# Expert weights all split in two, one pair's low part on GpSimd, experts 1 to 3 read ahead, and the merged branches laid out by token tile

### What does this kernel compute?

```python
merged = jax.nn.sigmoid(gate_pool) * y_pool + jax.nn.sigmoid(gate_conv) * y_conv
x = x + merged @ p['w_out']
x = x + hier_moe(rmsnorm(x, p['g_ffn']), ...)
...
for g in range(N_EXPERT_GROUPS):
    cg = combine * (g_top == g).astype(jnp.float32)[:, None]
    a = jnp.einsum('td,edf->tef', hf, w_gate[g])
    b = jnp.einsum('td,edf->tef', hf, w_up[g])
    act = (jax.nn.silu(a) * b) * cg[..., None]
    y = y + jnp.einsum('tef,efd->td', act, w_down[g]).astype(jnp.float32)
```

### Which lines change?

1. The merged branches are stored by token tile (all chunks' high parts, then all low parts, of one tile) in place of two arrays of the whole length; the last chunk's signals follow tile borders.
2. All eight chunks of gate and up are split (`WHOLE = 0`, four pairs). VectorE subtracts three pairs, GpSimd the fourth (`last_lo`), in its program between a gather and a scatter.
3. TensorE signals each pair of chunks, and ScalarE and VectorE prepare the first two pairs of expert `it+2` at the end of step `it`.
4. The weights of experts 1 and 2 are read in the second half of the output projection, those of expert 3 when it ends.

```diff
-PAIRS = 3
-WHOLE = KD - 2 * PAIRS
+WHOLE = 0
+PIECES = [slice(c, min(c + 2, KD)) for c in range(WHOLE, KD, 2)]
+PAIRS = len(PIECES)
+AHEAD = 2
...
+            EARLY_LOADS = {2: ((0, 0),), 3: ((0, 1),), 4: ((0, 2), (1, 0)), 5: ((1, 1),), 6: ((1, 2),),
+                           7: ((2, 0),), 8: ((2, 1),)}
...
+                    for e, part in EARLY_LOADS[t]:
+                        sp.wait_ge(s_o, TILES + 3 * e)
+                        load(e, 0, e, part)
             h2_store(TILES - 2)
+            load(2, 0, 2, 2)
             h2_store(TILES - 1)
             sp.wait_ge(s_o, 2 * TILES)
-            load(1, 1, 1)
+            for part in range(3):
+                load(WB - 1, 0, WB - 1, part)
...
+            def last_lo(it, u):
+
+                pool.wait_ge(s_gh, (it + 1) * PAIRS)
+                pool.tensor_tensor(wgu_lo[u][:, :, PIECES[-1], :], wgu[u][:, :, PIECES[-1], :],
+                                   wgu_hi[-1][:].bitcast(F32), ALU.subtract).then_inc(s_gl3, 1)
...
             def ahead(p, i, u):
 
                 gather(p, i + 1, u)
+                last_lo(p * GE + i * WB + u + 1, (u + 1) % WB)
                 scatter(p, i, u)
...
             def m_hi(j):
                 act.wait_ge(s_madd, 3 * (j + 1))
-                act.activation(h_hi[:, j, :], M[:, j, :], ACT.Copy).then_inc(s_mhi, 1)
+                act.activation(m_parts[:, 0, j], by_tile(j, 0, TILES - 1), ACT.Copy)
+                act.activation(m_parts_end[:, 0, j], M[:, j, FULL:T], ACT.Copy).then_inc(s_mhi, 1)
...
-                act.activation(XT[:, :, 0:CAP], ps[:, 0, :].rearrange("p (c t) -> p c t", c=4)[:, 0:WHOLE, 0:CAP], ACT.Copy)
                 act.activation(XT_hi[:, :, 0:CAP], split_chunks(), ACT.Copy).then_inc(s_xtA, 1)
...
@@ VectorE, step
                 if not last(i, u):
-                    gate_lo(it + 1, nu, 0)
                     x_turned(it + 1)
-                    gate_lo(it + 1, nu, 1)
+                    for j in range(AHEAD, PAIRS - 1):
+                        gate_lo(it + 1, nu, j)
...
+                if not ending(i, u):
+                    for j in range(AHEAD):
+                        gate_lo(it + 2, (u + 2) % WB, j)
...
@@ TensorE, step
-                for c in range(WHOLE):
-                    pe.matmul(both, XT[:, c, :], wgu[u][:, :, c, :], start=(c == 0), stop=False)
                 pe.wait_ge(s_xtD, it + 1)
                 for j in range(PAIRS):
-                    pe.wait_ge(s_gl, it * PAIRS + j + 1)
-                    for k in range(2):
-                        c = WHOLE + 2 * j + k
+                    if j < PAIRS - 1:
+                        pe.wait_ge(s_gl, it * (PAIRS - 1) + j + 1)
+                    else:
+                        pe.wait_ge(s_gl3, it + 1)
+                    for k, c in enumerate(range(PIECES[j].start, PIECES[j].stop)):
```

More of the change, by code:

```diff
@@ L90, in build @@
         h_lo = hT[:, HT:2 * HT].rearrange("p (k t) -> p k t", k=KD)
+        FULL = (TILES - 1) * P
+        m_parts = hT[:, 0:2 * KD * FULL].rearrange("p (t a k c) -> p a k t c", a=2, k=KD, c=P)
+        m_parts_end = hT[:, 2 * KD * FULL:2 * HT].rearrange("p (a k c) -> p a k c", a=2, k=KD)
         U = at("U", [P, GR, UW], F32, r_m)
@@ L221, in build @@
         Y = [at(f"Y{u}", [P, D], F32, o) for u, o in enumerate((r_uv + 24576, r_uv + 28672, r_s + 4352, r_wo))]
-        XT = at("XT", [P, WHOLE, P], F32, r_yp + 24576)
         XT_hi = at("XT_hi", [P, KD - WHOLE, P], F32R, r_yp + 24576 + WHOLE * P * 4)
@@ L226, in build @@
         wgu_lo = [at(f"wgu_lo{u}", [P, 2, KD, F], F32R, w_off[u]) for u in range(WB)]
-        wgu_hi = [at(f"wgu_hi{j}", [P, 2, 2, F], F32R, (r_w + 4096, r_w + 8192, r_s)[j]) for j in range(PAIRS)]
+        wgu_hi = [at(f"wgu_hi{j}", [P, 2, 2, F], F32R, (r_w + 4096, r_w + 8192, r_s, r_w + 16384)[j])[:, :, 0:PIECES[j].stop - PIECES[j].start]
+                  for j in range(PAIRS)]
         where = at("where", [P, 2, TILES, CAP], BF16, r_yp + 24576)
@@ L249, in build @@
         assert cur[0] <= r_m
-        g_fin_b = at("g_fin_b", [P, D], F32, r_w + 16384)
+        g_fin_b = at("g_fin_b", [P, D], F32, r_h + 61440)
         sq3 = at("sq3", [P, 2, D], F32, r_s)
@@ L345, in build @@
         s_xtD = sem("s_xtD")
-        s_gu = sem("s_gu")
         s_sg = sem("s_sg")
@@ L372, in build @@
         s_gl = sem("s_gl")
+        s_gp = sem("s_gp")
+        s_gl3 = sem("s_gl3")
         s_tact = sem("s_tact")
@@ L413, in last, with ending @@
             return isinstance(i, int) and i == GE // WB - 1 and u == WB - 1
+        def ending(i, u):
+            return isinstance(i, int) and i == GE // WB - 1 and u >= WB - 2
         def runs(c, hist):
@@ L490, in build, with by_tile, m_ready @@
         w_out_v = I["w_out"][0].rearrange("(k p) m -> p k m", p=P)
+        M_TILES = [(0, 2), (2, 5), (5, TILES - 1)]
+        def by_tile(j, a, b):
+            return M[:, j, a * P:b * P].rearrange("p (t c) -> p t c", c=P)
+        def m_ready(t):
+            return KD - 1 + next(c + 1 for c in range(CHUNKS) if t < M_TILES[c][1] or c == CHUNKS - 1)
         TAIL = [TILES - 1] + list(range(TILES - 1))
@@ L500, in act_turned @@
             return ps[:, 2 + u % 2, 0:KF * P].rearrange("p (c t) -> p c t", c=KF)[:, :, 0:CAP]
-        def pair(j):
-            return slice(WHOLE + 2 * j, WHOLE + 2 * j + 2)
         def split_chunks(rows=P):
@@ L508, in build @@
         BIAS, LN_G, LN_B, SCALE = 0, GR, 2 * GR, 3 * GR
-        PREP = 10
+        PREP = 9
         RANK_BANK = (7, 3)
@@ L601, in load @@
             def load(e, it, u, part=None):
-                parts = ((gate_v, wgu[u][:, 0], s_gu), (up_v, wgu[u][:, 1], s_gu), (down_v, wdn[u][:], s_down))
-                for src, dst, s_used in parts if part is None else parts[part:part + 1]:
+                parts = ((gate_v, wgu[u][:, 0], s_gp, PAIRS), (up_v, wgu[u][:, 1], s_gp, PAIRS), (down_v, wdn[u][:], s_down, 1))
+                for src, dst, s_used, each in parts if part is None else parts[part:part + 1]:
                     if part is None:
-                        wait(sp, s_used, it - WB + 1)
+                        wait(sp, s_used, (it - WB + 1) * each)
                     s1 = src[e] if isinstance(e, int) else src[bass.ds(e, 1)].rearrange("a p k f -> (a p) k f")
                     sp.dma_start(dst, s1).then_inc(s_wn[u] if src is down_v else s_wl[u], 16)
+            EARLY_LOADS = {2: ((0, 0),), 3: ((0, 1),), 4: ((0, 2), (1, 0)), 5: ((1, 1),), 6: ((1, 2),),
+                           7: ((2, 0),), 8: ((2, 1),)}
             for n in range(2 * TILES):
@@ L644, in _ @@
                             load(i * WB + u, p * GE + i * WB + u, u)
+            sp.wait_ge(s_tx, n_pass * GE)
+            sp.dma_start(g_fin_b[:], I["g_final"].partition_broadcast(P)).then_inc(s_gfin, 16)
             for u in range(WB):
@@ L743, in one @@
                     gather(p, 0, u)
+                    if u == 0:
+                        last_lo(p * GE, 0)
                 for u in range(WB):
@@ L749, in one @@
                 for u in range(WB):
+                    if not last(GE // WB - 1, u):
+                        last_lo(p * GE + GE - WB + u + 1, u + 1)
                     scatter(p, GE // WB - 1, u)
@@ L916, in _ @@
                 act.wait_ge(s_madd, 3 * (KD - 1) + c + 1)
-                act.activation(h_hi[:, KD - 1, c * CH:(c + 1) * CH], M[:, KD - 1, c * CH:(c + 1) * CH], ACT.Copy).then_inc(s_mhi, 1)
+                a, b = M_TILES[c]
+                op = act.activation(m_parts[:, 0, KD - 1, a:b], by_tile(KD - 1, a, b), ACT.Copy)
+                if c == CHUNKS - 1:
+                    op = act.activation(m_parts_end[:, 0, KD - 1], M[:, KD - 1, FULL:T], ACT.Copy)
+                op.then_inc(s_mhi, 1)
                 if c == 0:
@@ L952, in _, with gate_hi @@
             act.activation(h2[0:LAST, 0, :], h2[0:LAST, 0, :], ACT.Copy, scale=rstd[0:LAST, TILES - 1:TILES]).then_inc(s_h2e, 1)
-            def gate_hi(u, loads, j):
+            def gate_hi(it, u, loads, j):
                 act.wait_ge(s_wl[u], 32 * loads)
-                act.activation(wgu_hi[j][:], wgu[u][:, :, pair(j), :], ACT.Copy).then_inc(s_gh, 1)
+                wait(act, s_gp, (it - 1) * PAIRS + j + 1)
+                act.activation(wgu_hi[j][:], wgu[u][:, :, PIECES[j], :], ACT.Copy).then_inc(s_gh, 1)
             act.wait_ge(s_h2st[1], 16 * (TILES // 2))
@@ L960, in _ @@
             for j in range(PAIRS):
-                gate_hi(0, 1, j)
+                act.wait_ge(s_wl[0], 32)
+                act.activation(wgu_hi[j][:], wgu[0][:, :, PIECES[j], :], ACT.Copy).then_inc(s_gh, 1)
             rows_low(1)
@@ L972, in x_turned @@
                 act.wait_ge(s_tx, it + 1)
-                wait(act, s_gu, it)
-                act.activation(XT[:, :, 0:CAP], ps[:, 0, :].rearrange("p (c t) -> p c t", c=4)[:, 0:WHOLE, 0:CAP], ACT.Copy)
+                wait(act, s_gp, it * PAIRS)
                 act.activation(XT_hi[:, :, 0:CAP], split_chunks(), ACT.Copy).then_inc(s_xtA, 1)
@@ L999, in step @@
```

(64 more changed lines are left out.)

### What did one profiled run look like?

One profiled execution on the slowest core, in us unless ns is written; L12 is line 12 of the kernel. 1 busy time (PEld: TensorE's weight loads), 2 busy tenths in 40 slices (PEclk: granted clock), 3 DMA queues, 4 the chain that ended last, 5 costly groups with the idle time before them and its releaser, 6 DMA issues.

```text
span 965.6 us, 13243 instructions
## 1 busy us (share of the span) xinstructions
PE 940.0 (97%) x5038; PEld 820.1 (85%) x5038; DVE 671.7 (70%) x895; ACT 417.4 (43%) x654; POOL 103.7 (11%) x109
## 2 busy tenths in 40 slices
PE   8999999999999999999999999999999999999984
PEld 7999999999999999999888888677777777677741
DVE  6548878778788835437621358788888887788847
ACT  7512221321111148622301333667676766667724
POOL 0000000000000000000000003232323232232100
PEclk9999999999999999999999999999999999999998
DMA  9020111111112201012511434999999999999558
GB/s 299 8 66 25 46 40 44 39 47 55 34 52 63 72 23 44 23 33 98 161 44 62 181 112 183 316 387 383 363 384 377 366 360 370 372 386 381 189 204 357
DMA packets 73804, 170.15 MB, mean 176 GB/s; under 512 B 10908, under 2 KB 48300, under 8 KB 60402
## 3 DMA queue, kind: packets, MB, share of 16 engines
q1 hardware_dynamic: 64529, 152.05, 44.1%
q0 software_dynamic: 9216, 17.32, 5.6%
HBM read 156.83 MB, written 22.47 MB: 186 GB/s over the span
## 4 chain that ended last, share of the span: by engine, by line
PE 88%; DMA 6%; DVE 3%; ACT 1%; issue 1%; SPq 1%; DVEq 0%; POOLq 0%; ACTq 0%
PE ps L1595 43%; PE ps L1886 12%; PE ps L1792 10%; PE ps L1863 9%; PE ps L1878 5%; DMA wgu<-in_w_up 3%; DMA yy<-YK 2%; PE ps L1841 2%; PE ps L1679 2%; PE ps L1745 1%; PE ps L1618 1%; PE ps L1732 1%; DMA xs<-in_x_prompt 1%; PE ps L1673 1%; PE ps L1849 1%
## 5 line engine op out<-in xcount | busy, mean ns | idle before, releaser
L1595 PE MATMUL ps<-hT,w_hi 128*128 128x352 f32 x1344 | 328.5, 326 | 0.1
L1595 PEld LDWEIGHTS ps<-hT,w_hi 128*128 128x128 f32 x1344 | 235.1, 188 | 1.1 <-DVE hT L1048 0.3
L1595 PE MATMUL ps<-hT,w_lo 128*128 128x352 f32 x672 | 218.0, 324 | 0.0
L1120 DVE SCALAR_TENSOR_TENSOR C<-V,w_dw,C 128x1086 f32<-128x1086 f32 x120 | 154.8, 1345 | 0.3
L1448 DVE TENSOR_TENSOR wgu_lo<-wgu,wgu_hi 128x1024 fp32r<-128x1024 f32 x96 | 117.0, 1221 | 31.0 <-ACT wgu_hi L956 30.8
L1595 PEld LDWEIGHTS ps<-hT,w_lo 128*128 128x128 f32 x672 | 125.9, 187 | 0.0
L956 ACT ACTIVATE wgu_hi<-wgu 128x1024 fp32r<-128x1024 f32 x96 | 101.7, 1062 | 14.0 <-DMA wgu<-in_w_up 14.0
L1792 PE MATMUL ps<-wo_hi,hT 128*128 128x512 f32 x288 | 91.3, 398 | 1.2 <-DVE wo_lo L1198 1.2
L1055 DVE TENSOR_TENSOR w_lo<-w_raw,w_hi 128x1024 fp32r<-128x1024 f32 (+1 forms) x44 | 45.2, 1028 | 66.3 <-ACT w_hi L766 66.3
L1886 PE MATMUL ps<-wgu_hi,XT_hi 128*128 128x512 f32 x192 | 88.1, 459 | 0.0
L1475 DVE TENSOR_TENSOR wdn_lo<-wdn,wdn_hi 128x1024 fp32r<-128x1024 f32 x62 | 73.2, 1222 | 14.9 <-ACT wdn_hi L991 14.9
(11 more groups left out here) (250 smaller groups left out, 1500.2 us busy)
## 6 DMA issues: line engine op xcount, KB each, us to landing
wgu<-in_w_gate SPq DMA_DIRECT2D x32, 1024.0 KB, 17.7
wgu<-in_w_up SPq DMA_DIRECT2D x32, 1024.0 KB, 21.9
wdn<-in_w_down SPq DMA_DIRECT2D x32, 1024.0 KB, 17.4
w_raw<-in_w_in SPq DMA_DIRECT2D x28, 512.0 KB, 3.9
yy<-YK SPq DMA_DIRECT2D x8, 1024.0 KB, 13.0
xs<-in_x_prompt SPq DMA_DIRECT2D x8, 512.0 KB, 7.6
wo_raw<-in_w_out SPq DMA_DIRECT2D x8, 512.0 KB, 5.1
xr<-in_x_prompt SPq DMA_DIRECT2D x16, 256.0 KB, 2.7
```

The costliest lines, as they stand in the source:

```text
L1120: op = dve.scalar_tensor_tensor(out=C[:, g, :], in0=V[:, g, k:k + CWID], scalar=w_dw[:, g, k:k + 1], in1=C[:, g, :], op0=ALU.mult, op1=ALU ...
L1595: op = pe.matmul(ps[:, bank_of(m, c), 0:CH], a[s][:, k, :], r[:, k, c * CH:(c + 1) * CH], start=(k == 0 and q == 0), stop=(k == K - 1 and ...
```

### What were the times without the change?

| what | value |
|---|---|
| time, median of 3 | 966.17 us |
| span of the profiled execution | 965.6 us |
| PE busy | 940.0 us (97%) |
| DVE busy | 671.7 us (70%) |
| ACT busy | 417.4 us (43%) |
| POOL busy | 103.7 us (11%) |
| PE, share of the chain that ended last | 88% |
| mean granted TensorE clock | 0.992 |

### What was expected?

TensorE bound the expert loop before, at 9.75 us a step; GpSimd's late low part would make a step 13.4 us, 3.65 us more for 31 steps: +113 us, less a microsecond or two, giving 1078 us, range 1040 to 1118.

### Did it help?

New time over old: 1.1402, so slower.

The changed kernel takes 1102.72 us (median of 4 runs, 1099.86 to 1105.39), the kernel before 966.63 us beside it: a ratio of 1.1402, 95% interval 1.1379 to 1.1426. It is slower by 14%.

What follows compares the result with a forecast made beforehand.

Steps and rivals of the forecast that it cites:

- The late low part: Expert loop: GpSimd's low part is ready near 8.8 us after gate and up begin, while TensorE wants it at 4.2 us.
- the six last matmuls of gate and up: Expert loop, TensorE after the low part arrives: six matmuls at about 0.233 us each, 1.4 us in all.
- GpSimd's way to the low part: Expert loop: scatter and gather leave GpSimd free 6.0 us after gate and up begin; subtraction takes about 2.5 us; ready near 8.8.
- the forecast's first sum: Expert loop: low part near 8.8 us, six matmuls 1.4 us, rest of step 3.8 us, about 14.0 us a step.
- The subtraction itself: GpSimd in the expert loop: about 2.5 us for 1,024 elements a partition, from a row of 1.28 us for 512.
- VectorE's earlier copy: Expert loop: VectorE, no longer pressed, copies the output sooner, so a step takes 13.4 us, not about 14.0.
- Giving back a microsecond or two: Early reads of experts 1 to 3 and the merged branches' new layout save a microsecond or two, DMA no longer limiting.
- The forecast's way to a faster kernel: Expert loop: low part arrives in time, 31 steps save 0.4 us each, kernel takes 953 us; faster by over 0.2%: 0.07.
- the 0.4 us that were forecast as saved: TensorE in the expert loop: splitting the two plain chunks turns 1.90 us into 1.4 us, saving near 0.4 us a step.

### Why was the prediction right, and where its terms were off?

**The main cause.** GpSimd runs its program in order, and the change put the low part of the fourth weight pair behind a scatter that waits for the down projection, while TensorE wants that low part in the gate and up that follow this same down projection. With the same GpSimd operations and only the low part moved ahead of the scatter, the kernel took 966.85 us and not 1102.72; with that low part made by VectorE and all else as changed, 964.95 us. The kernel before takes 967. That is the whole loss.

**Direction and size.** Forecast were 1078 us, 1040 to 1118; measured 1102.72. The late low part that was forecast is the one measured, and it is the larger of two parts of the loss, each shown by a run. From the kernel with the low part in time to the one with it late, but with extra matmuls that keep TensorE busy while it waits: 966.85 to 1059.24 us, 92 us, or 9.65 to 12.58 us a step, for the lateness. From there to the changed kernel: 43.5 us, or 12.58 to 14.00 us a step, for TensorE's clock, which falls to 1.2 GHz (0.50 granted) for some 2 to 6 us behind nearly every wait of 3.0 to 3.1 us. This second part the forecast did not have.

**The term that was missing** is this clock: the forecast had the six last matmuls of gate and up at 1.4 us, and they took 2.72 us. TensorE had no such waits in the loop of the kernel before, whose windows there are all at 1.00, so they did not show it; its tail, with PE busy 30.65 of 45 us and a granted clock of 0.87 (920 to 965 us), did. The Trainium skill ("TensorE: Matmul & The Clock Gate", section "What's actually happening") says that a gate passes half or all of the clock's pulses by how busy the array has been. This trace agrees in the main: 0.50 behind 26 of the 27 waits of 3.0 to 3.1 us, soon or at once, and 1.00 again once TensorE had worked for a while. Behind the one other wait of that length (it ended at 637.49) the clock stayed full, and why it did is open.

**The term that was too large** is GpSimd's way to the low part: forecast ready 8.8 us after gate and up begin, measured 7.4 us (700.68 to 708.06). The output was copied 0.97 us after that start, where the forecast's first sum took 1.57 from a loop in which VectorE was pressed; the scatter held GpSimd for 1.03 us and not 1.51; and gather and subtraction followed each other without a gap, where the 8.8 us hold some 0.3 beyond the terms named for them (6.0 and 2.5). The subtraction itself, forecast at 2.5 us from a GpSimd row of half its length, took 2.35. That row was called the only one of its kind, but the trace before has a second of the same form at 1.81 us, which would have given 3.6, so that this term came out close was in part luck:

```profile
584.33 1.81 POOL L705 TENSOR_TENSOR h<-x,g_ffn_b 32x512 f32<-32x512 f32 x1 [67.16 <-DMA H<-h]
```

The Trainium skill ("GPSIMD Engine Reference", section "Elementwise — side-by-side cycle accounting") gives about 2.6 cycles per element for two inputs and a clock of 1.2 GHz, an estimate of 2.2 us here; the trace's 2.35 is close to it. Of the 1.4 us between 8.8 and 7.4 the forecast had taken off 0.6 for VectorE's earlier copy (14.0 to 13.4 us a step), which is just what the copy gave. So 0.8 us too much stood against some 1.4 us for the clock that was missing, and that the two errors partly cancelled is luck. The 0.6 us that remain are 18.6 us over 31 steps; with the 4.0 us by which the experts start later, and the microsecond or two forecast as given back, they make up about 24 of the 24.7 us between 1078 and 1102.72.

**Giving back a microsecond or two.** The forecast had the early reads save that. The first expert was done later instead, by 4.0 us. In the changed kernel TensorE waits 2.71 us for the low part of the first tokens, which the two plain chunks of the kernel before did not need, and begins gate and up 1.5 us later (609.18, against 607.72). It then needs 8.4 us for them in place of 5.9, since more than half of their matmuls follow 0.43 us apart: the clock again.

```profile
607.72 1.96 PE L1878 MATMUL ps<-wgu,XT 128*128 128x512 f32 x4 [1.06 <-issue]
...
613.63 0.90 PE L1841 MATMUL ps<-ident,X 128*128 128x128 f32 x8
```

```profile
609.18 0.77 PE L1926 MATMUL ps<-wgu_hi,XT_hi 128*128 128x512 f32 x1 [2.71 <-DVE XT_lo L1493]
...
617.62 0.90 PE L1881 MATMUL ps<-ident,X 128*128 128x128 f32 x8
```

With the low part on VectorE the wait was 2.22 us and the delay 2.1 us. No run had the early reads alone, so what they are worth was not measured.

**The other side.** The forecast's way to a faster kernel, 953 us with the low part in time, was tested by moving the low part: 966.85 us. Where no engine waits, a step there takes 9.31 us (704.62 to 713.93) and one of the kernel before 9.68 us (702.99 to 712.67), near the 0.4 us that were forecast as saved; but the means are 9.65 and 9.75 us. In the same loop the DMA share is 1.01 to 1.02 at about 370 GB/s, and ScalarE waits 24.3 us for weights (14.0 us before, both from 620 to 900 us). At 370 GB/s a step of 9.65 us moves 3.6 MB, of which an expert's weights are 3.1 MB. That DMA is what eats the gain is argued from these rows and was not tested by a run. A rival is when the loads are issued, since SyncE waits in both kernels for TensorE's down projection ahead of them (230 and 234 of these 280 us).

### What carries over to other kernels?

An engine that is only 11% busy is not free: it runs in order, so ask what stands ahead of the new operation in its program, what that waits for, and whether the consumer comes before or after it. If the new operation stands behind something that waits for the same stage that the consumer follows, it is late in every iteration, and making it one step earlier, ahead of that wait, cures it: 1102.72 to 966.85 us here. And ask whether a new wait of TensorE costs more than its length: here 2.9 us of lateness a step cost 1.4 us more in clock. With the gather moved behind the subtraction (1034.51 us) the waits were 1.0 and 2.3 us by turns, slow matmuls followed only 4 of 29, and the granted clock was 0.98.

### What did the runs show of the hardware?

VectorE and GpSimd hold each other up, and which one pays depends on the moment. In the changed kernel VectorE's subtraction was issued 0.08 us after GpSimd's (705.78 and 705.70) and did not finish until that was done; the longest took 3.38 us instead of 1.22 (620 to 900 us, ns min/median/max):

```profile
L1486 DVE TENSOR_TENSOR wgu_lo<-wgu,wgu_hi x60: 1209/1226/3379, 620.4 to 896.9; 128x1024 fp32r<-128x1024 f32 x60
```

With the low part ahead of the scatter, GpSimd's subtraction began within one of VectorE's (704.75; VectorE's from 704.10) and took 2.84 us, while VectorE's copy of the output out of PSUM ran beside it in its usual 0.68 us. The Trainium skill ("SBUF — State Buffer", section "Who interferes with whom") says that a Vector instruction with two SBUF inputs contends with a GpSimd instruction that reads SBUF, that the port pair they share is an exclusive lock, and that the order of issue decides which of them blocks; these runs agree, at 3.38 against 1.22 us one way and 2.84 against 2.35 us the other.

GpSimd's time to issue a scatter is not a constant: 1.44 us in the kernel before, 1.03 in the changed one, 1.86 with the low part ahead of it (medians, 640 to 880 us). With the gather moved it was 1.02 and 1.83 us by turns. What sets it was not tested.
